# The SSD mixer's spread decay rows: loaded from an image in DRAM instead of built by VectorE

### What is the reference?

```python
dt = jax.nn.softplus(dt_raw + dt_bias)
da = (dt * -jnp.exp(a_log)).reshape(...).transpose(0, 3, 1, 2)
xdt = x * dt[..., None]
a_cum = jnp.cumsum(da, axis=-1)
causal = jnp.tril(jnp.ones((CHUNK, CHUNK), dtype=bool))
seg = jnp.exp(jnp.where(causal, a_cum[..., :, None] - a_cum[..., None, :], -jnp.inf))
scores = jnp.einsum('bclhn,bcshn->bhcls', cm, bm) * seg
y = jnp.einsum('bhcls,bcshp->bclhp', scores, xdt)
...
y = y + jnp.einsum('bclhn,cbhpn,bhcl->bclhp', cm, prev, jnp.exp(a_cum))
y = y + d_skip[:, None] * x
y = y.reshape(bsz, seqlen, SSD_INNER) * jax.nn.silu(z)
return rmsnorm(y, norm_g)
```

### What was edited?

`d_AT` (48 rows of decays) becomes `d_RH`, an image of the whole spread block for each of 16 chunks and three parts. Its pitch makes it diagonal: 16 rows are stored 17*128 elements apart and read 16*128 apart. In the preparation, 768 pieces of 4 KB of zeros are stored into it, then the decay rows with three DMAs for each block where there was one. In the SSD stream VectorE's product `heads` goes; instead three DMAs a chunk (16 rows of 4 KB each) fill one of two `RH` buffers, of which GpSimd copies the fixed rows once. The copy of C-B out of PSUM moves from VectorE (times the triangle, k = 8) to ScalarE (plain, k = 7, ahead of its square of the chunk before). VectorE's output copy into `yb` moves from k = 4 to k = 2, directly behind the scores of k = 9. Two scratch tiles of the preparation now share the place of others.

```diff
+        nc.sync.wait_ge(*rh_set.at(0))
+        nc.sync.dma_start(out=C.d_RH.rearrange("c r f -> (c r) f")[:, 0:32768].rearrange("q (h w) -> h q w", h=16),
+                          in_=C.RH[64:80].rearrange("p h l -> p (h l)").unsqueeze(1).to_broadcast([16, 48, 2048])
+                          ).then_inc(*zero_stored.inc())
...
-            nc.sync.dma_start(out=C.d_AT[:, tb], in_=parts[64:112, b]).then_inc(*part_stored.inc())
+            if b == 0:
+                nc.sync.wait_ge(*zero_stored.at(0))
+            for r in range(3):
+                nc.sync.dma_start(out=C.d_RH[4 * b:4 * b + 4, r].rearrange("c (h w) -> h c w", h=16)[:, :, 0:128],
+                                  in_=parts[64 + r * 16:80 + r * 16, b].rearrange("p (c t) -> p c t", c=4)).then_inc(*part_stored.inc())
...
-            nc.sync.dma_start(out=AT[c % 3][64:112], in_=C.d_AT[:, tok]).then_inc(*e.inc())
+            if c >= 2:
+                nc.sync.wait_ge(*seg_mm.at(4 * (c - 2) + 3))
+            for r in range(3):
+                nc.sync.dma_start(out=RH[c % 2][64 + r * 16:80 + r * 16].rearrange("p h l -> p (h l)"),
+                                  in_=C.d_RH[c, r, 0:32768].rearrange("(h w) -> h w", h=16)).then_inc(*e.inc())
...
+            if i < NT and k == 7:
+                for p in range(2):
+                    s.wait_ge(*cb_mm.at(2 * i + p))
+                    if i > 0:
+                        s.wait_ge(*sc_made.at(i - 1))
+                    s.copy(CBm[:].rearrange("p (q e) l -> p q e l", q=2)[:, :, p, :],
+                           R2[p][:, 0:256].rearrange("p (q l) -> p q l", q=2)).then_inc(*cb_kept.inc())
...
-            v.tensor_tensor(C.RH[64:112], AT[a3][64:112].unsqueeze(1).to_broadcast([48, 16, 128]),
-                            C.onehot[64:112, :].unsqueeze(2).to_broadcast([48, 16, 128]), ALU.mult).then_inc(*rh_made.inc())
...
+            if 0 <= i - 2 < NT and k == 2:
+                t = i - 2
+                b = t // 4
+                v.wait_ge(*y_turned.at(t))
+                if t % 4 == 0 and b > 0:
+                    v.wait_ge(*C.f_done("out", b - 1, 15))
+                v.tensor_tensor(yb[:, :, (t % 4) * 128:(t % 4 + 1) * 128],
+                                R3[0][:].bitcast(BF16).rearrange("p (k t) -> p k t", k=8),
+                                ng[:, :].unsqueeze(2).to_broadcast([128, 8, 128]), ALU.mult).then_inc(*y_out.inc())
...
-            if 0 <= i - 2 < NT and k == 4:
...
-            if i + 1 < NT and k == 7:
-                heads(i + 1)
...
-                    v.tensor_tensor(CBm[:].rearrange("p (q e) l -> p q e l", q=2)[:, :, p, :],
-                                    R2[p][:, 0:256].rearrange("p (q l) -> p q l", q=2),
-                                    C.trif[:, :].unsqueeze(1).to_broadcast([128, 2, 128]), ALU.mult).then_inc(*cb_masked.inc())
```

More of the change, by code:

```diff
@@ L227, in layer0_mixer @@
     C.d_LT = C.dram("d_LT", [112, L], BF16)
-    C.d_AT = C.dram("d_AT", [48, L], BF16)
+    C.d_RH = C.dram("d_RH", [NT, 3, 16 * 17 * 128], BF16)
     front(C)
@@ L285, in stage_a @@
     q1, q2 = C.sbuf("q1", [128, 16, 8, 16], F32), C.sbuf("q2", [128, 16, 8, 16], F32)
-    c1, c2 = C.sbuf("c1", [128, 16, 16], F32), C.sbuf("c2", [128, 16, 16], F32)
+    c1, c2 = (q[:, 0:2].rearrange("p a t m -> p (a t m)").rearrange("p (a n) -> p a n", n=16) for q in (q1, q2))
     d1, d2 = C.sbuf("cs1", [128, 16, 32], F32), C.sbuf("cs2", [128, 16, 32], F32)
@@ L313, in stage_a @@
     const_in, part_stored = C.event("prep_const_in", dma=True), C.event("part_stored", dma=True)
+    zero_stored = C.event("zero_stored", dma=True)
     step_exp, mag_exp, sined, dstep, gstep = C.events("step_exp", "mag_exp", "angle_sine", "s5_dve_step", "s5_pool_step")
@@ L1480, in ssd_stream @@
     LT = C.sbufs("x_LT", 3, [112, 128], BF16)
-    AT = C.sbufs("x_AT", 3, [112, 128], BF16)
+    RH = [C.RH, C.sbuf("x_RH2", [112, 16, 128], BF16)]
     x_c = C.sbufs("x_x", 2, [128, 1024], BF16)
@@ L1497, in ssd_stream @@
     a_in, x_in = C.slots("x_a_in", 3), C.slots("x_x_in", 2)
-    begun, rh_made, seg_mm, cb_mm, seg_exp, cb_masked, sc_made, xdt_made, xdd_made, tt_made = C.events(
-        "x_begun", "x_rh_made", "x_seg_mm", "x_cb_mm", "x_seg_exp", "x_cb_masked", "x_sc_made", "x_xdt_made", "x_xdd_made",
+    begun, rh_set, seg_mm, cb_mm, seg_exp, cb_kept, sc_made, xdt_made, xdd_made, tt_made = C.events(
+        "x_begun", "x_rh_set", "x_seg_mm", "x_cb_mm", "x_seg_exp", "x_cb_kept", "x_sc_made", "x_xdt_made", "x_xdd_made",
         "x_tt_made")
@@ L1561, in pe @@
                 if q == 0:
-                    t_.wait_ge(*a_in[a3].at(4 * (i // 3) + 3))
-                    t_.wait_ge(*rh_made.at(i))
+                    t_.wait_ge(*a_in[a3].at(6 * (i // 3) + 5))
+                    if i == 1:
+                        t_.wait_ge(*rh_set.at(0))
                 if i > 0 and q < 2:
-                    t_.wait_ge(*cb_masked.at(2 * (i - 1) + q))
+                    t_.wait_ge(*cb_kept.at(2 * (i - 1) + q))
                 if q >= 2:
                     t_.wait_ge(*seg_exp.at(4 * i + q - 2))
-                t_.matmul(R2[q % 2][:], LT[a3][:], C.RH[:, q * 4:(q + 1) * 4, :].rearrange("p h l -> p (h l)"), start=True,
+                t_.matmul(R2[q % 2][:], LT[a3][:], RH[i % 2][:, q * 4:(q + 1) * 4, :].rearrange("p h l -> p (h l)"), start=True,
                           stop=False)
@@ L1646, in dve @@
         v.memset(half[:], -0.5).then_inc(*begun.inc())
[L1648 to L1652, removed]
-            v.tensor_tensor(C.RH[64:112], AT[a3][64:112].unsqueeze(1).to_broadcast([48, 16, 128]),
-                            C.onehot[64:112, :].unsqueeze(2).to_broadcast([48, 16, 128]), ALU.mult).then_inc(*rh_made.inc())
-        heads(0)
         for i, k in steps():
@@ L1698, in dve @@
                 v.tensor_tensor(state[:], state[:], by_half(R3[2][:]), ALU.add).then_inc(*st_new.inc())
[L1699 to L1703, removed]
-                    v.tensor_tensor(CBm[:].rearrange("p (q e) l -> p q e l", q=2)[:, :, p, :],
-                                    R2[p][:, 0:256].rearrange("p (q l) -> p q l", q=2),
-                                    C.trif[:, :].unsqueeze(1).to_broadcast([128, 2, 128]), ALU.mult).then_inc(*cb_masked.inc())
             if i < NT and k == 9:
                 v.wait_ge(*seg_exp.at(4 * i + 3))
-                v.wait_ge(*cb_masked.at(2 * i + 1))
+                v.wait_ge(*cb_kept.at(2 * i + 1))
                 if i > 0:
@@ L1718, in pool @@
         g.wait_ge(*begun.at(2))
+        g.tensor_copy(RH[1][0:64], C.RH[0:64]).then_inc(*rh_set.inc())
         for i, k in steps():
```

### What did one profiled run look like?

The page is one execution under the profiler, slowest core; times in us unless marked ns, Lnnn a source line. Parts: engine busy times, 40 slices in busy tenths (PEclk is TensorE's granted clock), DMA queues, the critical chain, the costliest instruction groups (busy, mean ns, idle before and its releaser), DMA issues.

```text
span 2336.2 us, 35409 instructions; the slowest of 8 cores (2308.2 to 2336.2 us)
## 1 busy us (share of the span) xinstructions
PE 2008.5 (86%) x11428; PEld 937.6 (40%) x11428; DVE 1151.8 (49%) x1685; ACT 820.6 (35%) x1228; POOL 699.7 (30%) x1021
## 2 busy tenths in 40 slices
PE   4677688359999999999779999798988997999997
PEld 1444444123444444444334443344444453444333
DVE  5768786666546546422264333243544453453332
ACT  3145557224515516221231344343331331332411
POOL 5001011354444434323104200122443452453221
PEclk8689899559999999999879999899999998999999
DMA  6422212448999999999643642556898997998796
GB/s 163 63 46 51 45 49 90 111 107 139 151 173 159 152 169 157 140 136 152 111 90 96 142 106 79 134 147 148 140 166 159 169 179 145 167 164 139 116 212 147
DMA packets 239953, 304.11 MB, mean 130 GB/s; under 512 B 79952, under 2 KB 143504, under 8 KB 238112
## 3 DMA queue, kind: packets, MB, share of 16 engines
q0 software_dynamic: 97136, 188.33, 52.3%
q1 hardware_dynamic: 142640, 113.53, 16.8%
HBM read 438.02 MB, written 52.04 MB: 210 GB/s over the span
## 4 chain that ended last, share of the span: by engine, by line
PE 69%; DVE 12%; DMA 6%; issue 5%; ACT 4%; SPq 3%; POOL 1%; DVEq 0%; ACTq 0%; POOLq 0%; PEldq 0%
PE f_ps L1365 12%; PE l_ps L1365 10%; PE l_ps L1867 7%; PE f_ps L1320 7%; PE l_ps L1320 7%; PE l_ps L1342 5%; PE f_ps L1342 4%; DMA a_V<-d_V 2%; PE px L850 2%; PE l_x L2008 2%; SPq L2345 2%; DVE acc L922 2%; PE l_x L2047 1%; DMA l_region<-p_gu 1%; PE l_x L2053 1%
## 5 line engine op out<-in xcount | busy, mean ns | idle before, releaser
L1365 PE MATMUL l_ps<-l_region 128*128 128x512 bf16 x1408 | 330.3, 387 | 13.4 <-DVE l_region L1444 7.5
L1365 PE MATMUL f_ps<-f_hn,f_w 128*128 128x512 bf16 x1408 | 320.6, 382 | 7.4 <-DVE f_aT L1421 4.4
L1867 PE MATMUL l_ps<-l_region 128*128 128x512 bf16 x1024 | 240.9, 388 | 8.0 <-SPq L162 3.4
L1365 PEld LDWEIGHTS l_ps<-l_region 128*128 128x128 bf16 x1408 | 136.7, 99 | 179.5 <-issue 37.6
L1365 PEld LDWEIGHTS f_ps<-f_hn,f_w 128*128 128x128 bf16 x1408 | 134.8, 98 | 176.2 <-issue 22.4
L1292 POOL DMA_DIRECT2D l_region<-p_gu x176 | 94.8, 539 | 230.5 <-PE l_ps L1365 175.0
L1320 PE MATMUL l_ps<-l_region 128*128 128x512 bf16 x704 | 156.9, 379 | 0.0
L1320 PE MATMUL f_ps<-f_aT,f_w 128*128 128x512 bf16 x704 | 155.6, 379 | 0.0
L1292 POOL DMA_DIRECT2D f_w<-p_gu x176 | 94.7, 540 | 194.5 <-PE f_ps L1365 152.0
L1867 PEld LDWEIGHTS l_ps<-l_region 128*128 128x128 bf16 x1024 | 100.1, 100 | 122.9 <-issue 21.1
L1878 ACT ACTIVATE l_region<-l_ps 128x512 bf16<-128x512 f32 x128 | 76.0, 597 | 201.6 <-PE l_ps L1867 191.2
(11 more groups left out here) (372 smaller groups left out, 3351.7 us busy)
## 6 DMA issues: line engine op xcount, KB each, us to landing
f_w<-p_gu POOLq DMA_DIRECT2D x176, 256.0 KB, 5.9
l_region<-p_gu POOLq DMA_DIRECT2D x176, 256.0 KB, 8.5
f_w<-p_dn POOLq DMA_DIRECT2D x64, 352.0 KB, 9.8
l_region<-p_dn POOLq DMA_DIRECT2D x64, 352.0 KB, 9.4
l_region<-p_out POOLq DMA_DIRECT2D x64, 256.0 KB, 5.6
f_w<-p_out POOLq DMA_DIRECT2D x64, 192.0 KB, 5.1
l_region<-p_vg POOLq DMA_DIRECT2D x9, 1024.0 KB, 10.4
hT<-p_xT SPq DMA_DIRECT2D x4, 2048.0 KB, 20.4
```

The lines of the kernel that those rows point to most:

```text
L1365: ins = t_.matmul(ps[i % 3][:], w[:, k, :], hn[:, k, :], start=(k == 0), stop=(k == KT - 1))
L1867: ins = nc.tensor.matmul(C.P3[n % 3][:], hnT[:, k, t * 128:(t + 1) * 128], w_ring[i % 3][:, k, :], start=(k == 0), stop=(k == KT - 1))
```

### How long did it take before?

| what | value |
|---|---|
| median of 3 runs | 2332.23 us |
| profiled execution, its own time | 2337.73 us |
| its span (core 5, the slowest; the cores span 2308.2 to 2336.2) | 2336.2 us |
| busy: PE, DVE, ACT, POOL | 86%, 49%, 35%, 30% |
| 432 to 510 us: PE, DVE, ACT, POOL busy | 36.14, 60.66, 21.43, 40.29 of 78 us; granted clock 0.50 |
| 560 to 700 us: PE, DVE, ACT, POOL busy | 135.66, 71.21, 62.03, 62.49 of 140 us; granted clock 0.99 |
| 120 to 150 us: PE busy | 16.75 of 30 us; granted clock 0.72 |
| DMA share of 432 to 510 us, of 560 to 700 us | 0.32, 0.92 |

### What was predicted before the run?

The prediction took a loop through VectorE to bound SSD alone (422 to 510 us) and PE, 97% busy, to bound the rest. Sum: 2332.2 - 12 - 2 + 1.5, about 2320 us, range 2310 to 2328 us.

### Did it help?

The kernel now needs 0.67% less time.

The changed kernel takes 2320.71 us (median of 14 runs, against 2335.05 us for the kernel before in 14 runs); the ratio is 0.9933, with a 95% interval of 0.9919 to 0.9947. On the 2332 us of before that is 15.6 us less (12.4 to 18.9). Forecast were 2320 us, 12.2 us less. The total was right; two of its three parts were not. Of the 14 runs 3 before and 4 after took over 150 us longer than the rest (one die of the chip with a lower granted clock, where it was recorded), so the ratio leaves them out, and what follows compares cores 0 to 3 in executions in which they were not slowed so, unless it names a core.

A forecast was written before the change was run, and what follows sets the result against it.

The forecast's parts named there:

- three parts: Terms of the forecast sum: SSD running alone 12 us less, woven stretch 2 us less, preparation 1.5 us more.
- The SSD-only loop: SSD alone, 422 to 510 us: 4.3 us off a chunk, about 0.9 back, period 18.0 to about 14.6 us.
- the turn of the chunk before: SSD-only loop: about 0.9 us on PE ahead of the output matmuls, input ready about 4.2 us after the gate ends.
- waits of 6.7 us for the output copy: Woven stretch: PE's waits for this copy should shrink by perhaps 3 us as it runs beside the first half's matmuls.
- new waits for ScalarE: Woven stretch: PE may wait anew for ScalarE, which now makes the masked copies; may take 1 us.
- what VectorE does hardly counts: From the end of the SSD-only stretch on, PE is busy 97% of the time, so VectorE's work hardly matters.
- closing chain: End of the preparation: more DMA issues on its last chain make it end 1 to 2 us later.
- way to 2338 us: Strongest slower case: zeros and 196 KB loads delay weight loads where DMA share is 0.92 or more; slower had chance 0.04.

### Why the total was right and its parts were not

**What made the kernel 15.6 us faster.** The woven stretch, in which the SSD mixer's steps lie between those of the FFN and TensorE is busy 96 to 98% of the time, gave 17.5 us, and the stretch in which SSD runs alone 12.3; the preparation took 10.45 back. In the woven stretch, 8.5 us come with the output copy moved to directly behind the scores (the kernel before with that edit alone: 553.2 us for the stretch against 561.7), 0.95 us with VectorE's product left out, and 8.05 us with the masked copy of C-B gone from VectorE, added one after the other in this order. The last is not its 0.8 us a chunk: without the masks VectorE's score product starts ahead of GpSimd's product on `x_x`, and of two such products the one that starts second is held up. With the masks put back alone the stretch took 552.25 us; two score products in it, which GpSimd's products got ahead of, took 5.58 us instead of 2.29, and TensorE stood 2.2 us each time for an FFN product behind them; the other 3.6 of the 8.05 us go for the most part with a granted clock of 0.97 in place of 1.00 in the 50 us around each (3 us, estimated as 3% of two times 50 us). With the masks put back and GpSimd made to wait for the scores, the stretch took 544.05 us, as in the changed kernel (544.2). Of the 12.3 us of SSD alone, 3.05 come with the early output copy, 6.75 with the product and 2.5 with the masks, in the same order.

**The SSD-only loop: right, with one term small.** The forecast was a period of 14.6 us instead of 18.0, with the turn of the chunk before as the new limit, and 12 us in all. The period is 15.2 us, the chain runs through the square, GpSimd, ScalarE and the turn, and the stretch is 12.3 us shorter. Of the 0.6 us by which the period is longer, 0.47 are GpSimd's step of 1.40 us for which 0.93 was read from the chain before. That step takes 0.25 us on its own; in both kernels it ended with the VectorE product beside it, so its length before was set by what the change moves.

**The woven stretch: mechanism right in part, size wrong.** The forecast was that TensorE's waits of 6.7 us for the output copy shrink by perhaps 3 us and that new waits for ScalarE may take 1 us: 2 us net, and 17.5 were measured. It held that from there on "what VectorE does hardly counts"; its busy time hardly does (0.95 us for the product), but where its instructions stand and which of them starts first gave the rest. This is the term of the sum that was mis-sized most. The waits went altogether and not by half: TensorE had waited for the end of a copy that stood between two halves of the output, and with the copy beside the first half nothing was left to wait for. TensorE's granted clock, 0.97 before in two windows of 50 us with such waits, is 1.00 there now. The waits for the FFN's product `f_aT` stood in the trace before with 4.4 us and have no term in the sum, nor has the score product's longest time there (5.96 us against a least of 2.28, on the same shape). And TensorE's waits for ScalarE's `x_seg` did not grow (3.0 us before, 3.1 after).

**The preparation: wrong.** "The preparation ends 1 to 2 us later, by more DMA issues on its closing chain" came out as 10.45 us, and not by those issues: this term named the wrong cause. The zeros alone, stored by the kernel before into a tensor that nothing reads, made its preparation 11.75 us longer; half of them made it 0.1 us longer. Full DMA engines held back two instruction packets, which came at 78 to 82 us before, until 86 to 90 us, and TensorE stood for 9.7 us. The forecast looked for harm from the zeros at weight loads where the share of DMA was 0.92 and more (its way to 2338 us); its sum has no term for them in the preparation. The error of about +9 us here and that of about -15.5 us in the woven stretch offset each other for the most part. That the forecast of 12.2 us less lies close to the 15.6 us measured is luck.

**Contention by the loads of 196 KB a chunk: none seen.** The forecast's way to 2338 us also named the loads that fill the buffers of spread decays. TensorE has no wait for a DMA in the woven stretch, before or after.

### What carries over to other kernels?

Give a bulk store that nothing needs soon a place by what else is due on the DMA engines, instructions of a long unrolled program among it, and cut it so that it ends before: half of these zeros were free, all of them cost 11.75 us. (Where the other half could go for nothing was not tried.) When the same VectorE instruction shows two durations, look at what GpSimd runs beside it and who started first; one wait that puts GpSimd second was worth 8.2 us of this kernel's woven stretch with the masks on VectorE (552.25 to 544.05), the product taken off VectorE 0.95. And ask of each term of a sum whether the trace before has other waits for the same engine: two waits that had no term here, those for `f_aT`, were 4.4 us, more than the 2 us that the whole stretch was given.

### What did the runs show of the hardware that was not expected?

- An instruction load can stall TensorE behind data: a packet of 16 KB on a queue of instructions came 9 us later beside a stream of 4 KB packets at 101 GB/s, and TensorE stood 9.7 us, until 2 us after it. The Trainium skill, in "Runtime: NRT & Kernel Launch", section "Instruction fetch mechanics", says that each engine's instructions are fetched in 16 KiB blocks by a DMA queue of its own and that this is mostly hidden. The block size agrees with the packets (1.62 MB in 99 of them on that queue); that the load is mostly hidden did not hold here while the zeros filled 96% of the DMA engines' time, and the measurement decides.
- A VectorE product of two SBUF tiles of 2.29 us took 5.58 us behind two GpSimd products of 1.9 us each, although the second of them started 1.52 us after it; and a GpSimd product of 1.91 us took 3.47 us behind the VectorE product. Even a GpSimd step on 128x1 values went from 0.25 to 1.40 us beside it.
- 3.1 MB from 16 partitions to DRAM in pieces of 4 KB went at 101 GB/s while they filled 96% of the DMA engines' time; loads of x over 128 partitions, in the same preparation, reached 401 to 414 GB/s in single slices of 1 us. Whether the 16 source partitions or the pieces set this was not tried.
